# RMS norms that transpose the residual stream itself and apply the inverse root to projection outputs

## The diff under test

Transposes read `X` itself, with no scaling ahead of them. The inverse root is applied behind the projection: as a column to outputs with tokens on partitions; as a row, which TensorE spreads over all partitions and ScalarE keeps in `RR`, to outputs with tokens along the free dimension; and for the MLP and the SwiGLU's up branch as a factor in the residual add behind the down projection (the gate is multiplied by `RR` ahead of its SiLU). The norm between the blocks is folded: its gain is multiplied into the next norm's, and a root of roots is used. ScalarE and VectorE alternate between halves of the next weight chunk and blocks of the activations, and TensorE waits for a weight chunk by halves. The twelve unused matmuls become three. The diff, cut to its core:

```diff
-    norm("mlp0")
+    norm("mlp0", rows=False, factor="square")
     up("mlp_up", w["mlp_w1"][0], 0, FF1 // TCOLS, post="relu2", dest="h")
-    down("mlp_down", w["mlp_w2"][0], FF1)
+    down("mlp_down", w["mlp_w2"][0], FF1, factor=True)
...
     for l in range(2):
         if l == 1:
...
 
-        norm(f"ffn{l}0", ("k", 0, 1) if l == 0 else ("v", 1, 0), again=l == 1)
+        norm(f"ffn{l}0", ("v", l, 0), again=l == 1, factor="half", twice=l == 0)
+        if l == 0:
+            p.add("fill", "fill", 1, 1, fill=dict(what="k", l=0, c=1), w=w["mem_w_kv"][0])
...
-            def chunk_ready(g):
-                pe.wait_ge(w_lo, 2 * g + 2)
+            def chunk_ready(g, h=1):
+
+                pe.wait_ge(w_lo, 2 * g + h + 1)
...
             def up_chunk(g, u, slot, pair, xn=XN, first=True, between=None,
-                         at=(1, 3)):
-
-
-                chunk_ready(g)
+                         at=(1, 3), by_k=False):
+
+
                 acc_free(u)
                 if xn is XM:
                     pe.wait_ge(xm_done, 4)
-                for fb in range(2):
+                steps = [(fb, k) for fb in range(2) for k in range(KD)]
+                for fb, k in sorted(steps, key=lambda x: x[1]) if by_k else steps:
                     bank = PS[:, 2 * pair + fb, :]
...
+                    if fb == 0 and k % 4 == 0:
+                        chunk_ready(g, k // 4)
+                    if fb == 0 and first and xn is XN and k % 2 == 0:
+                        pe.wait_ge(n_lo, xn_ready + k // 2 + 1)
...
             def down_chunk(st, g, staged, slot, first, final):
-                chunk_ready(g)
                 pe.wait_ge(st_lo, staged)
                 ncols, ks_n = st["ncols"], st["ks"]
+                by_half = (ncols, ks_n) == (D, 2)
+                chunk_ready(g, 0 if by_half else 1)
                 for t in range(TT):
                     if first and t == 1 and st["src"] == "h" and not st["each"]:
                         pe.wait_ge(h_done, st["h0"])
 
                     steps = [(ks, b) for ks in range(ks_n) for b in range(2)]
-                    for ks, b in sorted(steps, key=lambda x: x[1]) if final else steps:
+                    order = sorted(steps, key=lambda x: x[1]) if final else steps
+                    for at, (ks, b) in enumerate(order):
+                        if by_half and t == 0 and ks and not any(k for k, _ in order[:at]):
+                            chunk_ready(g, 1)
                         x = slice(ks * S + t * P, ks * S + (t + 1) * P)
                         lo, hi = b * 512, min(ncols, b * 512 + 512)
...
+            def turn_rows(x, b):
+
+                for k in (2 * b, 2 * b + 1):
+                    for t in range(TT):
+                        at = (k % 2) * S + t * P
+                        last = tr(PS[:, 4 + b, at:at + P], x[:, t, k * P:(k + 1) * P], ident)
+                last.then_inc(n_tr, 1)
+
+            def turn(st):
+
+
+                for b in range(4):
+                    if st["x0"]:
+                        pe.wait_ge(x_new, st["x0"] - (1 if b < 2 else 0))
+                    elif b == 0:
+                        pe.wait_ge(x_in[0], 16)
+                        pe.wait_ge(x_in[1], 16)
+                    turn_rows(X, b)
+
+            def spread(st):
+
+                pe.wait_ge(n_rstd, 2 * st["norm"]["i"] + (4 if st["norm"]["twice"] else 2))
+                pe.wait_ge(n_lo, xn_ready + 4)
+                for t in range(TT):
+                    last = mm(PS[:, 4, t * P:(t + 1) * P], rstd_of(t).to_broadcast([P, P]), ident,
+                              start=True, stop=True)
+                last.then_inc(r_rows, 1)
 
...
                     if st["fill"] and not st["again"]:
-                        fill_chunk(st, turn)
+                        fill_chunk(st, lambda: turn(st))
                     else:
                         if st["x0"] and not st["fill"]:
 
                             acc_free(u0)
-                            for _ in range(12):
+                            for _ in range(3):
                                 mm(PS[:, 2 * pairs[0], :], XN[:, 0, 0, 0:P], both_halves(XN, 0),
                                    start=True, stop=True)
...
+                elif kind == "norm":
+                    if g0 and not st["again"]:
+                        square(st, 0)
+                    if st["fill"]:
                         ahead(g0, slots[0])
-                    if kind == "norm":
-                        act.wait_ge(chunk_done, g0) if g0 else None
                         round_xs(st, XN, 4, range(4))
-                    if st.get("fill") and st["fill"]["what"] == "k":
+                    else:
+
+
+                        round_xs(st, XN, 4, (0, 1))
+                        if g0 == 0:
+                            act.wait_ge(raw_tail, 1)
+                            split_hi(0, 0)
+                            square(st, 0)
+                        else:
+                            split_hi(g0 + 1, slots[1], (0,))
+                        round_xs(st, XN, 4, (2, 3))
+                        if g0 == 0:
+                            split_hi(1, 1, (0,))
+                    if not st["again"]:
+                        square(st, 1)
+                    if st["lone"]:
+                        split_hi(g0 + 1, slots[1], (1,))
+                    if st["fill"] and st["fill"]["what"] == "k":
                         cross(g0, u0, pairs[0])
+                elif kind == "fill":
...
+            def by_rows(dst, n):
+
+
+                dve.wait_ge(up_sum, n)
+                v = dst.rearrange("p (f t) -> p f t", f=2)
+                return V.tensor_tensor(v, v, RR[:].unsqueeze(1).to_broadcast([P, 2, S]), ALU.mult)
 
             def rest_xs(st, dst, bank, b):
...
+            def scale_x(st, rstd):
+
+                for t in range(TT):
+                    dve.wait_ge(n_rstd, 2 * st["i"] + t + 1)
+                    for b in range(2):
+                        h = slice(b * 512, b * 512 + 512)
+                        V.scalar_tensor_tensor(X[:, t, h], X[:, t, h], rstd(t), GF[:, h],
+                                               ALU.mult, ALU.mult).then_inc(x_new, 1)
+
             dve.wait_ge(first_in, 32)
...
+                    if kind == "norm" and st["lone"]:
+
                         for b in range(4):
                             rest_xs(st, XN, 4 + b, b).then_inc(n_lo, 1)
+                            if b % 2 and g0:
+                                split_lo(g0 + 1, slots[1], (b // 2,))
+                            elif b == 1:
+                                split_lo(0, 0)
+                            elif b == 3:
+                                split_lo(1, 1)
+                    else:
+                        ahead(g0, slots[0])
+                        for b in range(4) if kind == "norm" else ():
+                            rest_xs(st, XN, 4 + b, b).then_inc(n_lo, 1)
+                    if st.get("twice"):
...
+                                if starts(i, s):
+                                    dve.wait_ge(r_kept, rows_at)
+                                by_rows(dst, st["sum0"] + c + 1).then_inc(acc_read, 1)
                             else:
+                                if starts(i, s):
+                                    dve.wait_ge(n_sq, 4 * (st["norm"]["i"] + 1))
                                 dve.wait_ge(h_done, st["h0"] + c)
...
                         dve.wait_ge(chunk_done, g0 + 2 * i + 1)
                         dve.wait_ge(h_done, st["h0"] + i)
                         add_halves(st, T1, u0 + 2 * i, pairs[0]).then_inc(acc_read, 1)
-                        ahead(g0 + 2 * i + 1, slots[1])
+                        if starts(i) and st["raised"]:
+                            ahead(g0 + 1, slots[1])
+                            dve.wait_ge(r_kept, rows_at)
+                        dve.wait_ge(acc_read, u0 + 2 * i + 1)
+                        V.tensor_tensor(T1.rearrange("p (f t) -> p f t", f=2),
+                                        T1.rearrange("p (f t) -> p f t", f=2),
+                                        RR[:].unsqueeze(1).to_broadcast([P, 2, S]),
+                                        ALU.mult).then_inc(gate_scaled, 1)
+                        if not (starts(i) and st["raised"]):
+                            ahead(g0 + 2 * i + 1, slots[1])
                         dve.wait_ge(chunk_done, g0 + 2 * i + 2)
                         add_halves(st, T2, u0 + 2 * i + 1, pairs[1]).then_inc(acc_read, 1)
...
-                        V.tensor_copy(region(at, 2 * ncols).rearrange("p (t n) -> p t n", t=2),
-                                      PS[:, 2 * p:2 * p + 2, 0:ncols]).then_inc(acc_read, 1)
+                        for t in range(TT):
+                            last = V.tensor_scalar(region(at + t * ncols, ncols), PS[:, 2 * p + t, 0:ncols],
+                                                   rstd_of(t), None, ALU.mult)
...
-                    repeat(dve, n // 2, body)
```

(123 more changed lines are left out.)

246 lines of the change are left out of this document (145 added, 101 removed).

## The program it belongs to

```python
def rmsnorm(x, g):
    y = xf * lax.rsqrt(jnp.mean(xf * xf, axis=-1, keepdims=True) + RMS_EPS)
    return (y * g).astype(x.dtype)

def sq_relu_mlp(xn, w1, w2):
    return jnp.square(jax.nn.relu(xn @ w1)) @ w2

def swiglu(h, w_gate_up, w_down):
    gu = h @ w_gate_up
    gate, up = gu[..., :D_FF_2], gu[..., D_FF_2:]
    return (jax.nn.silu(gate) * up) @ w_down

x = first_block(x, ...)         # mixer, MLP, mixer, MLP, each x = x + f(rms_norm(x)); ends in rms_norm
...                             # second block, for l in 0, 1:
x = x + 0.5 * swiglu(rmsnorm(x, ffn_norm[l, 0]), ...)
h = rmsnorm(x, mix_norm[l])     # mixer: convolution or forgetting attention, and memory attention
x = x + 0.5 * swiglu(rmsnorm(x, ffn_norm[l, 1]), ...)
...
return rmsnorm(x, final_norm)
```

## Where the time went without the edit

| | before |
|---|---|
| time, median of 3 runs | 1936.98 us (1935.32 to 1937.48) |
| the profiled execution: its time, its span | 1936.47 us, 1934.7 us |
| TensorE matmuls busy | 1848.3 us (96%) |
| VectorE busy | 1209.9 us (63%) |
| ScalarE busy | 935.0 us (48%) |
| GpSimd busy | 271.9 us (14%) |
| mean granted TensorE clock | 0.987 |
| one VectorE split of half a chunk, x598 | 1333 ns |
| one VectorE product of gate and up, x44 | 776 ns |
| stretch 829 to 852 us (norm between the blocks): TensorE busy, granted clock | 21.19 us, 0.93 |

### One profiled run, no edit

How to read it: one execution, slowest core, us unless ns; L and a number is a source line. 1 busy time by engine, 2 the same in 40 slices (tenths; PEclk the granted TensorE clock), 3 DMA queues, 4 the chain that set the end, 5 groups by cost and what they waited for, 6 DMA issues and landing times.

```text
span 1934.7 us, 27716 instructions
## 1 busy us (share of the span) xinstructions
PE 1848.3 (96%) x9804; PEld 1558.3 (81%) x9804; DVE 1209.9 (63%) x1436; ACT 935.0 (48%) x1384; POOL 271.9 (14%) x219
## 2 busy tenths in 40 slices
PE   8789999999997999999999999999999999989998
PEld 7668887777776888888888878888888888778886
DVE  6866655666778666466556656564646556756554
ACT  6354445333346544455545446454545445545443
POOL 2110021212200101210011940002000011020012
PEclk9899999999999999999999999999999999999999
DMA  5525654454430565555555535555535555245553
GB/s 186 178 69 162 184 194 174 173 173 154 163 120 1 173 187 191 190 161 194 192 177 190 180 131 184 185 194 182 187 110 195 179 191 185 98 141 173 177 192 130
DMA packets 214812, 319.32 MB, mean 165 GB/s; under 512 B 5984, under 2 KB 167008, under 8 KB 214496
## 3 DMA queue, kind: packets, MB, share of 16 engines
q1 hardware_dynamic: 213616, 313.45, 48.7%
q0 software_dynamic: 848, 4.85, 0.7%
q10 hardware_dynamic: 288, 0.23, 0.0%
HBM read 317.46 MB, written 1.05 MB: 165 GB/s over the span
## 4 chain that ended last, share of the span: by engine, by line
PE 82%; DVE 11%; issue 3%; ACT 2%; DMA 1%; POOL 1%; DVEq 0%; ACTq 0%; POOLq 0%
PE PS L619 24%; PE PS L617 12%; PE PS L624 12%; PE PS L626 12%; PE PS L625 12%; DVE W_lo L1172 5%; PE PS L613 4%; PE PS L614 2%; PE PS L707 1%; PE PS L689 1%; PE PS L725 1%; DMA W_raw<-in_mem_w_kv 1%; DVE U L1420 1%; PE PS L742 1%; ACT U L1022 0%
## 5 line engine op out<-in xcount | busy, mean ns | idle before, releaser
L1172 DVE TENSOR_TENSOR W_lo<-W_raw,W_hi 128x1024 fp32r<-128x1024 f32 x598 | 772.7, 1333 | 291.9 <-ACT W_hi L953 290.7
L619 PE MATMUL PS<-XN,W_hi 128*128 128x512 f32 x2072 | 739.5, 396 | 0.0
L953 ACT ACTIVATE W_hi<-W_raw 128x1024 fp32r<-128x1024 f32 x598 | 598.1, 1050 | 183.2 <-PE PS L626 168.6
L617 PE MATMUL PS<-XN,W_lo 128*128 128x256 f32 x2072 | 579.0, 279 | 0.0
L619 PEld LDWEIGHTS PS<-XN,W_hi 128*128 128x128 f32 x2072 | 389.2, 188 | 80.0
L617 PEld LDWEIGHTS PS<-XN,W_lo 128*128 128x128 f32 x2072 | 391.1, 189 | 13.9
L1603 POOL TENSOR_TENSOR SX<-U,SX 128x512 fp32r<-128x512 f32 (+1 forms) x98 | 128.5, 1316 | 1334.0 <-ACT SX L1015 1334.0
L624 PE MATMUL PS<-W_hi,SX 128*128 128x512 f32 x780 | 303.9, 390 | 1.4 <-issue 1.3
L626 PE MATMUL PS<-W_hi,SX 128*128 128x512 f32 x780 | 303.1, 389 | 0.0
L625 PE MATMUL PS<-W_lo,SX 128*128 128x512 f32 x780 | 303.1, 389 | 0.0
L966 ACT ACTIVATE T<-PS 128x512 f32<-128x512 f32 x152 | 90.9, 598 | 437.9 <-PE PS L619 437.9
(11 more groups left out here) (144 smaller groups left out, 1526.6 us busy)
## 6 DMA issues: line engine op xcount, KB each, us to landing
W_raw<-in_ffn_w_gate_up SPq DMA_DIRECT2D x88, 1024.0 KB, 5.1
W_raw<-in_mlp_w SPq DMA_DIRECT2D x64, 1024.0 KB, 5.2
W_raw<-in_ffn_w_down SPq DMA_DIRECT2D x44, 1024.0 KB, 4.9
W_raw<-in_od_w_in SPq DMA_DIRECT2D x36, 1024.0 KB, 4.9
W_raw<-in_a_w_in SPq DMA_DIRECT2D x14, 1024.0 KB, 5.0
W_raw<-in_mem_w_kv SPq DMA_DIRECT2D x8, 1024.0 KB, 5.2
W_raw<-in_w_kvf SPq DMA_DIRECT2D x8, 1024.0 KB, 5.4
W_raw<-in_ev_w_in SPq DMA_DIRECT2D x6, 1024.0 KB, 5.8
```

Of the source, the lines that this page charges most:

```text
L617: mm(bank[:, S:], wT(W_lo, slot, k, fb), xn[:, k, 0, :], start=False, stop=False)
L619: last = mm(bank, wT(W_hi, slot, k, fb), both, start=False, stop=k == KD - 1)
L953: A(W_hi[:, slot, halves(h)], W_raw[:, slot, halves(h)], ACT.Copy).then_inc(w_hi, 1)
L1172: V.tensor_tensor(W_lo[:, slot, halves(h)], W_raw[:, slot, halves(h)], W_hi[:, slot, halves(h)], ALU.subtract).then_inc(w_lo, 1)
```

## Measured

Change in run time: -1.3%.

The changed kernel takes 1910.83 us (median of 4 runs, 1908.37 to 1912.29) against 1936.48 us for the kernel before (4 runs): a ratio of 0.9866, with a 95% interval of 0.9849 to 0.9884, or 25.7 us less. The profiled execution has a span of 1906.6 us, 28.1 us under that of before, at a mean granted clock of 0.989.

What follows compares the result with a forecast made beforehand. The prediction took the kernel to be bound by TensorE, busy 96% of the span. Its terms, 8 + 3 + 12 + 3 + 1 - 7 = 20 us, took 1937 to 1917 us, with a range of 1901 to 1934.

Steps and rivals of the forecast that it cites:

- three norms without a fill chunk: Norms such as the one ahead of the first MLP: squares, root and scaling leave the chain, 2.7 us each, 8 us.
- the first norm: The very first norm, at the kernel's start: 3 us won, the rest being hidden by weight loading.
- waiting for weights by halves: TensorE's waits for weight chunks: half a chunk is ready about 1.3 us sooner, 12 us back, mostly in the dilated projection.
- between the blocks: Norm between the two blocks: scaling and gain leave the path, 3 us won.
- the last norm: The kernel's last norm loses one pass of 0.7 us, counted as 1 us in the sum.
- new work: Ten broadcasts by TensorE, a row multiply ahead of four attentions and a later last residual add: together 7 us lost.
- The row multiply: Ahead of four attentions: 0.7 us each, part of the 7 us loss.
- The broadcasts by TensorE: Ten small broadcasts, 0.3 us each, estimated from the transposes; part of the 7 us loss.
- The later last residual add: The last residual add comes later, since a split stands ahead of the first ones; part of the 7 us loss.
- The strongest way to a slower kernel: Gate's multiply makes TensorE wait 0.7 us in all 44 rounds: 31 us lost, 1948 us; chance of slower 0.12.

## Afterwards

### Why the forecast came out, and where it was wrong

The forecast was 1917 us, 20 us less than before, from gains of 8 (three norms without a fill chunk), 3 (the first norm), 12 (waiting for weights by halves), 3 (between the blocks) and 1 (the last norm), less 7 of new work. Measured: 1910.83 us, 25.7 us less. The sign and the range held, but three terms were far off: waiting by halves gave twice what was counted, the first norm lost time where it should have gained, and the new work cost twice its term.

**The main cause is the waiting by halves.** With TensorE's waits by half chunks as the only edit to the kernel before (the halves alone), the time is 1910.5 us, the whole gain. With whole-chunk waits put back into the changed kernel, it is 1938.4 us, none of it. The mechanism was forecast, the size was not: 12 us were counted, 26 to 28 us measured. The trace before showed 22.6 us of waits for a low part in 20, and the forecast took about half of them, because the first half would be ready one split, 1.3 us, sooner. But each wait was at most 1.8 us and the mean 1.1 us, so even 1.3 us would have covered most of them. And 1.3 us is a mean: ahead of the twelve waits in the dilated projection the second half's split took 3.4 us beside an operation of GpSimd, so the first half was there 3.3 us sooner. Of 13.2 us of such waits in that stage 1.1 us were left with the halves alone and 1.6 us in the changed kernel. Waits shorter than the piece that no longer holds the start are to be counted nearly in full: here only the three of 1.7 us came back, as waits for the second half (0.4 us each with the halves alone). And they are to be counted higher than the trace lists them: a wait of 0.94 us cost 1.2 us between the starts of matmuls. The stage shrank by 14 us in the changed kernel (225.6 to 211.8), by 14.7 with the halves alone. The six up projections shrank by 7.5 us. Each had one wait of 1.2 us near its end, where the first half's split took 2.3 instead of 1.2 us beside GpSimd's subtraction for the down projection, and VectorE's product ahead of it about 1 us more than in other rounds.

**Three norms without a fill chunk: right mechanism, 8 us counted, 10.9 measured.** Gaps of 6.5, 6.5 and 8.2 us became 3.4 each. The third was longer before, and its gap ran at a granted clock of 0.88 between 1733 and 1741 us. Putting the squares and the root back ahead of the transposes raised the gaps to 5.6, 5.8 and 7.2 us and the time to 1922.8 us; putting nine unused matmuls back gave 5.5 us each and 1919.0 us. Each half of the edit is needed.

**The first norm: forecast 3 us faster, measured slower.** This step failed. The first projection matmul starts at 15.0 instead of 14.5 us (15.4 to 16.4 us in three other kernels with the same code up to there), and the even mixer's output projection at 128.8 instead of 122.9. In the changed kernel ScalarE starts no work until the first transposes are done at 9.9 us, and loads its table then; before, it did so at 4.8 us, while the gains were still being loaded:

```profile
9.89 1.28 ACT L1057 ACT_TABLE_LOAD   x1 [9.89 <-PE PS L721]
```

```profile
4.80 1.28 ACT L983 ACT_TABLE_LOAD   x1 [4.80 <-DMA X<-in_x]
```

It also splits the first weight chunk after the first roundings. With that split put ahead of the roundings again, the first projection matmul came at 14.5 us and the latents 1.7 us earlier, but the kernel was no faster (1910.5 us); the table load stood at 8.7 us there and not at 4.8. Behind it, VectorE's row multiplies lengthen the path to queries and keys; without them the output projection starts 3.0 us earlier. The forecast treated the start as one norm; it is a serial chain of small steps in which each engine's order counts. Of the 7.1 us by which the even mixer's output comes later than with the halves alone, about 3 to 4 stay unexplained.

**New work: 7 us counted; against the halves alone the change loses about 14 us.** By stages those are 7.1 us up to the even mixer's output (the first norm's loss is in it), 4.1 us around the memory attention (its query stage, the gap and the convolution) and 2.6 us in the dilated projection (0.9), the forgetting attention's projections and what follows them (0.4) and the last layer's projections ahead of its memory attention (1.2). They cancel the 11.2 us that the three norms win over the same kernel, and 4 us more at the fill norm, between the blocks and at the end. The row multiply was counted as 0.7 us ahead of each of four attentions. It stands behind 16 projection outputs and costs 6 us: without it the kernel takes 1904.8 us. The broadcasts by TensorE were counted as ten of 0.3 us. There are eight, of four small matmuls each. At 837.8 us, inside an up projection, the starts of the weight matmuls around one are 0.60 and 0.31 us apart, where they are 0.23 and 0.23 with the halves alone: 0.45 us. The later last residual add, the third part of the term, was not measured by itself.

**Between the blocks and at the end: 3 and 1 us counted, 3.6 and 1.2 measured.** 1.3 us of the 3.6 are the norms' own; 2.4 came with the halves alone.

**The strongest way to a slower kernel, the gate's multiply making TensorE wait in 44 rounds, did not happen.** The 44 multiplies of 692 ns are there, and each SwiGLU up projection is 1.0 to 1.6 us shorter than before; against the kernel with the halves alone, they are longer by 0.45, 0.45, 0.02 and 0.09 us. Three of the four hold a broadcast, all but the one at 0.02; in the last, the kernel with the halves alone started at a granted clock of 0.92, behind its longer gap, and the changed kernel at 1.00.

So the net came within 6 us by luck in part: an undersized gain and an undersized loss cancelled. The restructured norms by themselves come to nothing: they win 15 us in the norms and give 14 back.

### What to carry to other kernels

Where a consumer waits for a whole buffer that is produced in pieces and read in order, signal each piece: on this kernel that edit alone, a few lines, gave 26 us, and the rest of a large diff nothing on top. Look at the size of single waits, not only at their sum, and at how long the piece just before each of them took there, not at its mean: here the waits shorter than that piece went nearly whole. Arithmetic moved off one chain (the norm) lands on another (the opening of attention, the start of the program); ask for each new place who waits there, and what else holds the engine at that moment.

### What the runs showed of the hardware

VectorE operations that read two operands from on-chip memory and started while a GpSimd operation ran often ended only just behind it. Of the 598 weight splits in the kernel before, 103 took more than 1.4 us, up to 3.42, where one takes 1.21 alone, and each of the 103 met a GpSimd operation; they were behind 18 of the 20 waits for a low part. In the changed kernel, VectorE and then GpSimd at the latent query's rotation:

```profile
70.36 5.90 DVE L1390 TENSOR_TENSOR T<-U,K 128x256 f32<-128x256 f32 x1
76.18 0.28 DVE L1391 TENSOR_TENSOR T<-U,K 128x128 f32<-128x128 f32 x1
```

```profile
69.18 6.79 POOL L1815 TENSOR_TENSOR U<-U,K 128x3072 f32<-128x3072 f32 x1 [6.29 <-DMA U<-in_na_bias]
```

The first took 5.90 us, the same line at another moment 0.42; it ends 0.3 us behind GpSimd's. The kernel before has such an operation at 65.0 us (6.80 us), so it is nothing that the change brought. The row multiply took 1.76 us instead of 0.69 at 1104 us beside an operation of GpSimd of 1.26 us, and this one is what the memory attention's first scores waited for (3.6 us, against 1.5 before):

```profile
1104.12 1.76 DVE L1295 TENSOR_TENSOR U<-U,RR 128x512 f32<-128x512 f32 x1
```

```profile
1104.07 1.26 POOL L1854 TENSOR_TENSOR U<-U 128x512 f32<-128x512 f32 x1
```

The Trainium skill, page "SBUF — State Buffer", section "SBUF: two separate sides", says that the port pair which VectorE and GpSimd share is an exclusive lock and that a VectorE operation with two SBUF inputs waits for a GpSimd operation that reads SBUF to end. The trace agrees: 5.90 us instead of 0.42 beside an operation of 6.79 us that had started 1.2 us earlier and reads that memory too.

Small gains at the start were lost again where the granted clock of TensorE was lower: with the first weight chunk split ahead of the roundings, 16 transposes started 0.95 us earlier and took 1.28 us longer, at a clock of 0.50 (the lower level, 1.2 GHz) instead of 0.85.
